# First 1024 tokens loaded, scaled and squared by 128 tokens with all channels, instead of by channel blocks

## The edit

The transfers of x for groups 0 and 1 are cut by 128 tokens with all eight channel blocks, where they were cut by two channel blocks with 512 tokens; each still carries 512 KB. One VectorE instruction scales 128 tokens x 1024 channels, with the gain broadcast along the tokens, and one ScalarE instruction squares them. The eight blocks of squares are added as a tree of three adds (512, 256 and 128 elements wide), on VectorE for group 0 and on GpSimd for group 1. A v tile waits for one scaled block of its own, not for eight of its group. The sums of group 0 are multiplied by ones after the sixth v tile, where it was the third. The constants CSTF are loaded behind group 0 of x.

```diff
--- before.py
+++ after.py
@@ -138,7 +138,7 @@
 
 
 DVE_SUMS = (0, 10, 11, 12, 23)
-FIRST_SUMS = {2: ("ms", 0), 8: ("ms", 1), 11: ("bc", 0), 14: ("bc", 1)}
+FIRST_SUMS = {5: ("ms", 0), 8: ("ms", 1), 11: ("bc", 0), 14: ("bc", 1)}
 FIRST_COPIES = {13: 0, 16: 1}
 FIRST_TILES = [(0, 0), (0, 1), (0, 2), (0, 3), (1, 0), (1, 1), (0, 4), (0, 5), (0, 6), (0, 7)]
 NB0 = 12
@@ -680,7 +680,11 @@
 
     def term_of(n, k):
 
-        return FIRST[n][:, 512 + (k - 1) % 3 * 512:1024 + (k - 1) % 3 * 512] if n < 2 else SQT
+        return SQT
+
+    def squares_of(q):
+
+        return FIRST[q % 2][:, 512:1536]
 
     def spread_of(n):
 
@@ -732,7 +736,9 @@
 
         def mean_square(n, b):
 
-            pe.wait_ge(*added(n, 7))
+            if n == 0:
+                pe.wait_ge(*at("cstf"))
+            pe.wait_ge(*at(f"first_added{n}", 3) if n < 2 else added(n, 7))
             for i in range(4):
                 i_ = pe.matmul(PS[b][:, i:i + 1], lhsT=sums_of(n)[0][:, i * 128:(i + 1) * 128], rhs=ONESF[:, 0:1], start=True,
                                stop=True)
@@ -754,7 +760,6 @@
                 spread(x[1], b)
                 free[b] = at("rsb_made", x[1])
 
-        pe.wait_ge(*at("cstf"))
         for p in A_PHASES:
             ht = HT4[p % 2]
             bits = norm_bits(p)
@@ -764,9 +769,9 @@
                     b = next_bank("v", p, c, ii)
                     if p > 0 and c == 0 and ii % 4 == 0:
                         pe.wait_ge(*at("hn_made", 2 * p + ii // 4, 7))
+                    if p == 0 and c == 0:
+                        pe.wait_ge(*at("raw_made", ii // 4, ii % 4))
                     for k in range(8):
-                        if p == 0 and c == 0 and ii % 4 == 0:
-                            pe.wait_ge(*at("raw_made", ii // 4, k))
                         i_ = pe.matmul(PS[b][:, :], lhsT=(ht if p else XR4)[:, ii // 4, k, (ii % 4) * 128:(ii % 4 + 1) * 128],
                                        rhs=wv[k // 4][:, k % 4, :], start=k == 0, stop=k == 7)
                         if k == 7:
@@ -1028,17 +1033,12 @@
             if k == 0:
                 if n in (2, 3):
                     act.wait_ge(*at(f"x{n}"))
-                elif n < 2:
-                    pass
                 elif n < NB0:
                     act.wait_ge(*at("h_ple", n // 2 - 2, 7, n % 2))
                 if n > 1:
                     act.wait_ge(*at("bc_acc", BEFORE_NORM.get(n, n - 1)))
                 if 4 <= n < NB0:
                     act.wait_ge(*at("pin_acc", n // 2 - 2, 7, 1))
-            elif n < 2:
-                if k > 3:
-                    act.wait_ge(*added(n, k - 3))
             elif k == 1:
                 if n < NB0:
                     act.wait_ge(*at("hn_made", n - 1, 7))
@@ -1050,8 +1050,6 @@
                 act.wait_ge(*added(n, k - 1))
             if n >= NB0 + 4:
                 act.wait_ge(*ple_made(n - NB0 - 4 if n < NF0 else 4 + g, k))
-            if n < 2:
-                act.wait_ge(*at(f"x{n}_{k // 2}"))
             act.activation(out=term_of(n, k) if k else sums_of(n)[0], in_=H4[:, norm_group(n), k, :], func=AF.Square) \
                 .then_inc(*done("sq_made", n, k))
 
@@ -1069,10 +1067,19 @@
             elif x[0] == "rsb":
                 root(x[1], bank["bc", x[1]])
 
+        def first_square(n, q):
+            act.wait_ge(*at(f"x{n}_{q}"))
+            if q > 1:
+                act.wait_ge(*at(f"first_added{n}", q - 2))
+            elif n:
+                act.wait_ge(*at("first_added0", 2 + q))
+            act.activation(out=squares_of(q).rearrange("p (k t) -> p k t", t=128), in_=H4[:, n, :, q * 128:(q + 1) * 128],
+                           func=AF.Square).then_inc(*done("first_squared", n, q))
+
         act.wait_ge(*at("vec"))
         for n in (0, 1):
-            for k in range(8):
-                square(n, k)
+            for q in range(4):
+                first_square(n, q)
         for p in A_PHASES:
             bits = norm_bits(p)
             for t, (c, ii) in enumerate(value_tiles(p)):
@@ -1172,6 +1179,8 @@
                               op1=ALU.add).then_inc(*done("eps_made", n))
 
         def diagonal(n):
+            if n == 0:
+                dve.wait_ge(*at("cstf"))
             dve.wait_ge(*at("rst_made", STATS_OF.get(n, n)))
             if n in SPREAD_AFTER:
                 dve.wait_ge(*at("bc_acc", SPREAD_AFTER[n]))
@@ -1246,11 +1255,21 @@
                                          op1=ALU.add).then_inc(*done("b2_made", l, j))
 
         dve.wait_ge(*at("vec"))
-        dve.wait_ge(*at("cstf"))
-        def raw(n, k):
-            dve.wait_ge(*at(f"x{n}_{k // 2}"))
-            dve.tensor_scalar(out=XR4[:, n, k, :], in0=H4[:, n, k, :], scalar1=gain_of(n)[:, k:k + 1], scalar2=None, op0=ALU.mult) \
-                .then_inc(*done("raw_made", n, k))
+        def raw(n, q):
+            c0 = q * 128
+            dve.wait_ge(*at(f"x{n}_{q}"))
+            dve.tensor_tensor(out=XR4[:, n, :, c0:c0 + 128], in0=H4[:, n, :, c0:c0 + 128],
+                              in1=gain_of(n).unsqueeze(2).to_broadcast([128, 8, 128]), op=ALU.mult).then_inc(*done("raw_made", n, q))
+
+        def first_sums(n, q):
+            w = squares_of(q)
+            dve.wait_ge(*at("first_squared", n, q))
+            dve.tensor_tensor(out=w[:, 0:512], in0=w[:, 0:512], in1=w[:, 512:1024], op=ALU.add).then_inc(*done("halved", n, q, 0))
+            dve.wait_ge(*at("halved", n, q, 0))
+            dve.tensor_tensor(out=w[:, 0:256], in0=w[:, 0:256], in1=w[:, 256:512], op=ALU.add).then_inc(*done("halved", n, q, 1))
+            dve.wait_ge(*at("halved", n, q, 1))
+            dve.tensor_tensor(out=FIRST[n][:, q * 128:(q + 1) * 128], in0=w[:, 0:128], in1=w[:, 128:256], op=ALU.add) \
+                .then_inc(*done(f"first_added{n}", q))
 
         def first_norms(t):
             if t in (3, 7):
@@ -1258,16 +1277,15 @@
             elif 14 <= t < 30:
                 normalise((t - 14) // 8, (t - 14) % 8)
 
-        for i in range(4):
-            raw(0, 2 * i)
-            raw(0, 2 * i + 1)
-            add_square(0, i + 1)
-        for k in range(5, 8):
-            add_square(0, k)
-        for k in range(8):
-            raw(1, k)
-            if k == 3:
-                mean(0, bank["ms", 0])
+        raw(0, 0)
+        for q in range(1, 4):
+            raw(0, q)
+            first_sums(0, q - 1)
+        raw(1, 0)
+        first_sums(0, 3)
+        for q in range(1, 4):
+            raw(1, q)
+        mean(0, bank["ms", 0])
         mean(1, bank["ms", 1])
         for p in A_PHASES:
             bits = norm_bits(p)
@@ -1508,9 +1526,19 @@
         pool.wait_ge(*at("x1_1"))
         for _ in range(NS - 2):
             load_next("WV")
-        for k in range(1, 8):
-            add_square(1, k)
-            if k == 3:
+        def first_sums(q):
+            w = squares_of(q)
+            pool.wait_ge(*at("first_squared", 1, q))
+            pool.tensor_tensor(out=w[:, 0:512], in0=w[:, 0:512], in1=w[:, 512:1024], op=ALU.add).then_inc(*done("quartered", q, 0))
+            pool.wait_ge(*at("quartered", q, 0))
+            pool.tensor_tensor(out=w[:, 0:256], in0=w[:, 0:256], in1=w[:, 256:512], op=ALU.add).then_inc(*done("quartered", q, 1))
+            pool.wait_ge(*at("quartered", q, 1))
+            pool.tensor_tensor(out=FIRST[1][:, q * 128:(q + 1) * 128], in0=w[:, 0:128], in1=w[:, 128:256], op=ALU.add) \
+                .then_inc(*done("first_added1", q))
+
+        for q in range(4):
+            first_sums(q)
+            if q == 2:
                 inverse_root(0)
         for _ in range(2):
             load_next("WV")
@@ -1600,14 +1628,17 @@
             sp.dma_start(out=BS, in_=bs_d[l * 128:(l + 1) * 128, :]).then_inc(*done("bs", l, by=16))
 
         sp.dma_start(out=VEC[:, :], in_=vecs_d[:, :]).then_inc(*done("vec", by=16))
-        sp.dma_start(out=CSTF[:, :], in_=cstf_d[:, :]).then_inc(*done("cstf", by=16))
         def stream_in(g, c, n):
             c0 = g * 4096 + c * 512
             return sp.dma_start(out=H[:, c0:c0 + n * 512], in_=x_d[:, c0:c0 + n * 512])
 
         for g in range(2):
-            for i in range(4):
-                stream_in(g, 2 * i, 2).then_inc(*done(f"x{g}_{i}", by=16))
+            src = x_d[:, g * 4096:(g + 1) * 4096].rearrange("p (k t) -> p k t", t=512)
+            for q in range(4):
+                sp.dma_start(out=H4[:, g, :, q * 128:(q + 1) * 128], in_=src[:, :, q * 128:(q + 1) * 128]) \
+                    .then_inc(*done(f"x{g}_{q}", by=16))
+            if g == 0:
+                sp.dma_start(out=CSTF[:, :], in_=cstf_d[:, :]).then_inc(*done("cstf", by=16))
         sp.wait_ge(*at("v_acc", 0, 1, 7))
         for i in range(2):
             stream_in(2, 4 * i, 4).then_inc(*done("x2", by=16))
```

## The program it belongs to

```python
def rmsnorm(x, g):
    y = x * lax.rsqrt(jnp.mean(x * x, axis=-1, keepdims=True) + EPS)
    return y * g

def gmlp_mixer(hn, w_in, ln_g, ln_b, w_s, b_s, w_out):
    z = hn @ w_in                                  # 1024 -> 3 * 2048
    u, v, gate = jnp.split(z, 3, axis=-1)
    u = jax.nn.gelu(u, approximate=False)
    v = layernorm(jax.nn.gelu(v, approximate=False), ln_g, ln_b)
    ...                                            # masked mix over 128 tokens, w_s and b_s
    return (u * sv * jax.nn.silu(gate)) @ w_out

for i in range(DEPTH):
    hn = rmsnorm(h, norm_g[i])
    mix = gmlp_mixer(hn, ...) if i < N_A else ...
    h = h + mix
    h = h + jax.nn.sigmoid(h @ ple_gate_w[i]) * (p[i] @ ple_w[i])
return rmsnorm(h, final_g)
```

## Baseline

| what | value |
|---|---|
| time, median of 3 runs (lowest, highest) | 2184.74 us (2183.25, 2511.47) |
| profiled execution: its time, its span | 2178.35 us, 2177.3 us |
| TensorE busy, mean granted clock of the slowest core | 1995.3 us (92%), 0.969 |
| VectorE, ScalarE, GpSimd busy | 1559.5, 872.4, 1021.9 us |
| TensorE's waits for the ring's weights, first 110 us | 23.6 us in 2 waits, the longest 17.4 us |
| TensorE's waits for the scaled x (L1252), first 110 us | 1.3 us in 3 waits |
| first scaling by VectorE, after waiting for x | 13.62 us |
| first square's table load by ScalarE, after waiting for x | 13.59 us |

### One profiled run, no edit

One profiled execution on the slowest core, in us unless ns is written; L12 is line 12 of the kernel. 1 busy time (PEld: TensorE's weight loads), 2 busy tenths in 40 slices (PEclk: granted clock), 3 DMA queues, 4 the chain that ended last, 5 costly groups with the idle time before them and its releaser, 6 DMA issues.

```text
span 2177.3 us, 36537 instructions; the slowest of 8 cores (2168.4 to 2177.3 us)
## 1 busy us (share of the span) xinstructions
PE 1995.3 (92%) x9428; PEld 902.2 (41%) x9428; DVE 1559.5 (72%) x2140; ACT 872.4 (40%) x1631; POOL 1021.9 (47%) x1200
## 2 busy tenths in 40 slices
PE   6899999999999999999999977989896887879896
PEld 2344444444444444444444432334342332334343
DVE  4777355873568735686445999999757999989765
ACT  3343033420333203432043654546544555556542
POOL 3131002310032100231011888888867899899871
PEclk9999999999999999999999998999998898999998
DMA  7688554895549944589454887788765776877784
GB/s 147 155 126 124 83 85 78 119 133 81 89 78 135 127 72 76 89 130 131 67 87 98 156 176 136 162 165 171 166 168 111 153 159 129 174 158 194 160 208 145
DMA packets 360309, 283.29 MB, mean 130 GB/s; under 512 B 306352, under 2 KB 308656, under 8 KB 358832
## 3 DMA queue, kind: packets, MB, share of 16 engines
q1 hardware_dynamic: 330112, 166.97, 34.8%
q0 software_dynamic: 30000, 113.98, 34.3%
HBM read 313.06 MB, written 33.55 MB: 159 GB/s over the span
## 4 chain that ended last, share of the span: by engine, by line
PE 69%; DVE 12%; issue 8%; POOL 5%; DMA 3%; ACT 2%; DVEq 0%; SPq 0%; POOLq 0%; ACTq 0%
PE ps L770 9%; PE ps L805 9%; PE ps L811 9%; PE ps L829 9%; PE ps L957 8%; PE ps L842 5%; PE ps L972 3%; PE ps L986 3%; PE ps L919 3%; DVE BP L1374 3%; POOL HTO L1576 3%; PE ps L939 3%; DVE BP L1378 2%; PE ps L863 1%; DVE BP L1371 1%
## 5 line engine op out<-in xcount | busy, mean ns | idle before, releaser
L1576 POOL TENSOR_TENSOR HTO<-BP 128x512 bf16<-128x512 f32 (+1 forms) x480 | 426.8, 906 | 121.1 <-DVE BP L1371 75.1
L1457 POOL DMA_DIRECT2D RING<-wts x172 | 94.0, 547 | 794.9 <-PE ps L811 207.4
L1133 ACT ACTIVATE ps<-ps 128x512 f32<-128x512 f32 (+3 forms) x640 | 321.1, 521 | 316.4 <-PE ps L919 314.0
L1374 DVE TENSOR_TENSOR_SCAN BP<-ps,BP,CST 128x512 f32<-128x512 f32 x256 | 313.0, 1265 | 29.2 <-POOL HTO L1576 22.1
L919 PE MATMUL ps<-XK,MISC 128*128 128x512 bf16 (+3 forms) x640 | 212.2, 359 | 98.4 <-DVE BP L1374 56.3
L957 PE MATMUL ps<-HTA,RING 128*128 128x512 bf16 x1024 | 269.8, 401 | 12.6 <-DVE HTA L1204 11.9
L1371 DVE TENSOR_TENSOR_SCAN BP<-ps,CST 128x512 f32<-128x512 f32 (+3 forms) x256 | 195.6, 804 | 53.3 <-ACT ps L1133 47.3
L829 PE MATMUL ps<-XK,RING 128*128 128x512 bf16 x1024 | 223.0, 379 | 3.0 <-DVE XK L1314 2.6
L1485 POOL TENSOR_TENSOR SQQ<-SQQ 128x512 f32<-128x512 f32 x105 | 135.4, 1289 | 87.1 <-ACT SQQ L1055 86.7
L939 PE MATMUL ps<-AT_ALL,GV 128*128 128x512 bf16 (+3 forms) x640 | 157.4, 362 | 17.6 <-DMA AT_ALL<-HTO 7.3
L1106 ACT ACTIVATE SI<-ps 128x512 f32<-128x512 f32 x64 | 38.2, 597 | 328.2 <-PE ps L842 326.4
(11 more groups left out here) (126 smaller groups left out, 3257.2 us busy)
## 6 DMA issues: line engine op xcount, KB each, us to landing
RING<-wts POOLq DMA_DIRECT2D x140, 512.0 KB, 8.0
RING<-wb SPq DMA_DIRECT2D x104, 512.0 KB, 4.3
wb<-wts POOLq DMA_DIRECT2D x48, 512.0 KB, 11.9
RING<-wb SPq DMA_DIRECT2D x61, 320.0 KB, 3.7
RING<-wts POOLq DMA_DIRECT2D x32, 320.0 KB, 4.2
y<-H SPq DMA_DIRECT2D x32, 256.0 KB, 2.8
AT_ALL<-HTO SPq DMA_TRANSPOSE x288, 3.3
H<-x SPq DMA_DIRECT2D x8, 512.0 KB, 17.1
```

The source lines that it names most:

```text
L1133: act.activation(out=z, in_=z, func=AF.Sigmoid, scale=-float(SCALE)).then_inc(*done("sn_made", u))
L1374: dve.tensor_tensor_scan(out=P3[:, ii, 0:512][:, ::-1], data0=PS[u % Z_RING][:, :], data1=MASK, initial=P3[:, ii, 512:513], op0=ALU.mult, ...
L1576: pool.tensor_tensor(out=AA[u % (2 * AA_PAIRS)][:, c0:], in0=before, in1=left, op=ALU.subtract).then_inc(*done("a_made", u))
```

## On the chip

The edit hardly moved the run time (+0.39%).

| | kernel before | changed kernel |
|---|---|---|
| median of 20 runs (lowest, highest) | 2183.22 us (2178.35, 2511.47) | 2190.39 us (2185.89, 2471.68) |
| ratio of the times, 95% interval | 1 | 1.0039 (1.0024 to 1.0053) |
| profiled execution, span of the slowest core | 2177.3 us (core 4) | 2186.5 us (core 5) |
| spans of the eight cores | 2168.4 to 2177.3 us | 2176.4 to 2186.5 us |
| TensorE busy | 1995.3 us | 1998.4 us |

The change cost 0.4%, about 8 us by the ratio and 4.7 us by the medians of the runs under 2198 us (2187.5 against 2182.8 us). That is less than 2%, but clear of the measurement.

What follows compares the result with a forecast made beforehand. The first 55 us of 2177.3 us were taken as bound by what feeds TensorE. About 1 us gained and x landing some 4 us later were put near zero together: 2184.5 us, range 2178 to 2191.

Steps and rivals of the forecast that it cites:

- at most 5 us to be had at the head of the kernel: First 55 us: TensorE work makes 31.3 us where 36.4 us pass, from 17.38 to 53.74 us; at most 5 us gain.
- about 1 us gained there: First weight pair: the eighth tile, needing a bank back, ends about 36.4 us, against 37.41 us before; 1 us gained.
- about as much lost by slower transfers: Transfers of x at the start: 512 B packets cost 19 us of all engines, not 15; gain and loss near zero.
- TensorE starts when the ring's weights land: First tile: TensorE's start, at 17.38 us in the kernel before, is released by the ring's weights, not by x.
- The root comes at about 34 us, and the eighth tile ends at about 36.4 us: First 512 tokens: root behind three GpSimd trees, about 34 us; eighth tile needs a bank back, ends about 36.4 us.
- Three trees were put at 2.4 us each: GpSimd ahead of the first root: trees of about 2.4 us each, from 1.29 us for 512 elements, starting after 24.51 us.
- VectorE paces the tiles at 2.7 us instead of 1.73 us: First tiles: per 128 tokens VectorE's multiply and adds need 2.7 us, against 1.73 us of TensorE.
- x and the weights behind it come some 4 us later: Second half of x lands some 4 us later, and with it the second pair's weights, held until x1_1 lands.
- A pause of 10 us before the second pair, the rival on the slower side: Small packets lose more against the weights' queue, TensorE pauses 10 us before the second pair; 2194 us, no separate chance given.
- Everything behind follows at the same distance: After the head: TensorE waits for weights, so everything follows the moves of GpSimd's loads at 37.41 and 53.74 us.
- 0.69 us for one: VectorE in the head: one 1024-element multiply per 128 tokens priced as two of 0.69 us by the old shape.

## Afterwards

### Why the prediction was wrong

The forecast was no change, 2184.5 us: at most 5 us to be had at the head of the kernel, about 1 us gained there, and about as much lost by slower transfers. Measured was 2190.39 us and a ratio of 1.0039 (1.0024 to 1.0053), slower by 8 us; the medians of the runs under 2198 us differ by 4.7 us, and by 3.4 us when the changed kernel was measured again. The time fell inside the range of 2178 to 2191 us, but the direction was missed.

**The main cause is the place that the change gives the first sums and root.** The sums of the first 512 tokens go to TensorE after the sixth tile instead of the third, and GpSimd takes their root behind three trees of the second 512 tokens instead of three adds. The root comes at 38.5 instead of 29.4 us, the Gelu that needs it holds the banks, TensorE waits, and each slot of the weights' ring is released and loaded later: the fourth pair's loads went out at 62.7 instead of 53.4 us. Moving only that place, later, in the kernel before cost 7.9 us (2188.1 against 2180.2 us), as much as the whole change or more. Moving it back in the changed kernel, with the new transfers, scalings and trees kept, brought 2180.7 us against 2180.2. The intervals of the two ratios (1.0028, 0.9999 to 1.0058, and 1.0011, 0.9949 to 1.0074) do not part them by themselves; the runs under 2198 us do (2184.2 to 2193.3 us with the place late, 2179.1 to 2183.3 us with it back), and so do the events in the traces. Which engine's queue counts most was not parted, as both edits moved the sums on TensorE, the mean on VectorE and the root on GpSimd together. On one core of the changed kernel (core 4) the mean was done 4.9 us later than before (33.5 against 28.6 us), and GpSimd's queue added another 2.8 us. In the kernel before with the place moved, GpSimd stood idle for 3.8 to 6.3 us ahead of the root, and what came late was the mean.

Step by step:

- *TensorE starts when the ring's weights land.* Right: at 14.5 to 17.7 us over the cores, on each released by the weights, before 16.5 to 17.7 us. A start up to 2.4 us earlier on one core was not counted.
- *The root comes at about 34 us, and the eighth tile ends at about 36.4 us.* This is the step that failed. The root started at 36.6 to 40.2 us and the third pair's loads, behind the eighth tile, went out at 41.9 to 46.2 us. On core 4, whose loads behind x1_1, the second of the four transfers of the second 512 tokens, went out as early as before (24.66 and 24.51 us), the root still came 7.6 us late, so there it was not the transfers. Two terms were mis-sized. Three trees were put at 2.4 us each, 7.2 us. From the first add at 26.14 us to the root at 37.28 us it took 11.1 us: the third tree, with VectorE idle, took 2.7 us, so some 3 us of the 11.1 are GpSimd's and VectorE's instructions holding each other up (a tree's 512 wide add took 2.25 us beside VectorE and 1.27 us alone). And the forecast knew that the eighth tile needs a bank back, but did not let the wait grow with the root: it was 4.94 us on this core, and behind it 16 matmuls took 5.21 us instead of 3.61 us.
- *A second wait was not seen at all.* With the sums three tiles later the banks are taken in another order: the third tile of the second weight pair gets the bank of the fifth tile, which needs the second root, where it had that of the fourth. It waited 1.51 us for its Gelu on every core; the kernel before has no such wait, and with the sums put back after the fourth tile there was none either.
- *VectorE paces the tiles at 2.7 us instead of 1.73 us.* Right as long as GpSimd is idle: tiles started 2.66 us apart (23.46 and 26.12 us). Beside GpSimd the next wait was 1.99 us instead of 0.77 us, as three scalings took 4.82 us.
- *x and the weights behind it come some 4 us later.* Right in size as an upper bound: GpSimd's loads behind x1_1 went out at 24.0 to 28.2 us, before at 23.8 to 24.6 us, 2.1 us later in the median. The packets took about 2.3 us more of the engines (30.4% instead of 28.3% of 110 us), not 4 us. What the forecast did not have is the issuing queue: SyncE spent 12.09 us on four transfers of x, where eight had taken 5.50 us, and on the slowest core the chain of work that ended last runs through these issues to GpSimd's loads at 27.99 us, before 23.81 us. A pause of 10 us before the second pair, the rival on the slower side, did not come: TensorE waited for no weights there.
- *Everything behind follows at the same distance.* Not quite, as the second wait comes in between: the third pair's loads were 7.1 us later and the fourth pair's 9.3 us (medians of the cores), and the first tile of u 7.4 us.

The sum for one core closes. In the kernel before core 4 needs 53.74 - 17.38 = 36.4 us from its first tile to the fourth pair's loads, in the changed one 61.38 - 15.01 = 46.4 us. Of the 10.0 us more, 9.0 us are waits of TensorE (10.34 against 1.3 us): 6.45 us new ones for the Gelu, 2.6 us more for the scaling. The last 1.0 us is what is left for TensorE's slower pace, with a granted clock of 0.96 and 0.95 in stretches where it had been 1.00. The earlier start gives 2.4 us back, which leaves 7.6 us.

What followed absorbed a part on some cores. TensorE waited for the fourth pair's own landing before too (6.3 us before, 2.2 us after on core 4, where the first tile of u came only 2.8 us later and the span was 0.8 us shorter in the end). Over the eight cores it did not: the u tiles began at 88.0 us on average before and at 94.9 us after, and from there to the end it took 2085.9 and 2085.8 us. So the delay that reached the u tiles stayed to the end.

That VectorE's 1024 wide scaling is no better than the old one is seen in the rows as well: it took 1.22 us, where two of the old 512 wide ones took 0.88 us with GpSimd idle. The forecast had read 0.69 us for one from a mean that mixed undisturbed and held-up ones. The Trainium skill, "VectorE: DVE Perf Modes", section "The perf-mode tier table", says that a `tensor_tensor` in 32 bit stays at the basic rate, where `tensor_scalar` can run at twice that; the trace agrees, as the gain was a scalar of the old instruction and is a second tensor of the new one.

On the hold-up, the Trainium skill, "SBUF — State Buffer", section "SBUF: two separate sides", says that VectorE and GpSimd share one pair of ports as a lock held for a whole instruction, taken by a VectorE instruction in a two-port mode, or by one with two inputs in SBUF when GpSimd's reads SBUF too. The runs agree: a 256 wide add took 1.30 us beside a GpSimd add of 1.56 us, and 0.42 us in each of its eight instances with the trees taken off GpSimd. Taking them off did not bring the time back, however (ratio to the kernel before 1.0027, the changed kernel beside it 1.0020): VectorE then had 1.4 us more work per tree ahead of the mean, and the root still came at 36.9 us. So the hold-up is a part of the delay, and with it gone the root still stands too late in a queue, this time VectorE's.

Open is how much of the ratio the transfers carry. Put alone into the kernel before they cost 6.5 us (2186.7 against 2180.2), but there they also delay the first tile from 17.4 to 20.0 us on core 4, which the changed kernel does not have. With the place moved back and the new transfers kept the whole was 0.5 us over the kernel before, though the loads still went out 3.7 us later and a wait of 4.1 us for VectorE's last tree remained; so beside an early root the transfers cost little, and what they add beside a late one is not shown. The changed kernel was also not measured side by side with these two.

### What to carry to other kernels

When a change regroups work, write down for each engine's queue what now stands ahead of the small instruction that others wait for (here a root of 4 elements per partition, and before it the sums on TensorE and the mean on VectorE), and follow it through to the bank, the slot and the load that it frees: 9 us of delay in it became 9 us at the loads, and 7 us at the next stage. A deferred factor lets the first tiles run early, but only as many as there are banks; the tile that comes back to the first bank sets its deadline. And price VectorE and GpSimd at the same time as held up by each other, with undisturbed instances taken from the timeline and not from a mean.

### What the runs showed of the hardware

- VectorE and GpSimd held each other up in both directions: GpSimd's 512 wide add 2.25 instead of 1.27 us, VectorE's 256 wide add 1.30 instead of 0.42 us, and a one-input scaling of 512 elements 1.49 us beside continuous GpSimd adds, 0.65 us with GpSimd mostly at a small root, 0.44 us with it idle.
- Transfers of 512 KB in 1024 pieces of 512 B cost the DMA engines little: 9328 packets took 30.4% of 16 engines' 110 us, where 2160 had taken 28.3% for the same bytes. They held the queue that issues: on the slowest core SyncE spent 0.41 and 0.57 us on the first two, 4.59 and 9.10 us on the third and fourth, and 2.08 us on a plain transfer behind them that had taken 0.42 us. The hold came only behind others still under way; what limits it is not shown. The second half of x was issued later for it, and on that core this lies on the chain that ended last.
- Behind a wait of 4.94 us TensorE was slow for a while: 16 matmuls in 5.21 us, where 16 took 3.61 us behind a wait of 1.51 us. The granted clock from 40 to 44 us was 0.67, so part of that stretch ran at 1.2 GHz and the rest at 2.4. So such a wait cost 1.6 us more than its own length.
